# Earlier placement of ScalarE's weight splits in the mixing stage of a hybrid GLA and sliding-window encoder step

**Profile.** One profiled execution on the slowest core, in us unless ns is written; L12 is line 12 of the kernel. 1 busy time (PEld: TensorE's weight loads), 2 busy tenths in 40 slices (PEclk: granted clock), 3 DMA queues, 4 the chain that ended last, 5 costly groups with the idle time before them and its releaser, 6 DMA issues.

```text
span 727.3 us, 7897 instructions; the slowest of 8 cores (721.2 to 727.3 us)
## 1 busy us (share of the span) xinstructions
PE 703.2 (97%) x2963; PEld 514.0 (71%) x2963; DVE 414.2 (57%) x617; ACT 246.0 (34%) x313; POOL 237.1 (33%) x103
## 2 busy tenths in 40 slices
PE   8999999999999999999999899899899999999995
PEld 4788888888888888888887666676666645566663
DVE  4695554645546441121116458789852487798895
ACT  5522222222222213121223236233122334755674
POOL 0465454444444534434443444324432000000000
PEclk9999999999999999999999999999999999999998
DMA  8424322323233223332333455332747299999992
GB/s 272 143 87 126 107 87 87 114 89 87 88 90 109 80 83 102 87 102 79 99 96 120 131 173 176 114 146 87 232 133 244 77 313 336 342 313 345 325 336 113
DMA packets 32902, 113.99 MB, mean 157 GB/s; under 512 B 4320, under 2 KB 4928, under 8 KB 32864
## 3 DMA queue, kind: packets, MB, share of 16 engines
q1 hardware_dynamic: 30752, 109.81, 47.0%
q10 hardware_dynamic: 2112, 3.67, 1.7%
HBM read 112.38 MB, written 1.18 MB: 156 GB/s over the span
## 4 chain that ended last, share of the span: by engine, by line
PE 72%; DVE 11%; DMA 10%; issue 3%; ACT 2%; POOL 1%; ACTq 1%; DVEq 0%; SPq 0%
PE bank L621 70%; DMA raw<-f 7%; DMA raw<-mix 2%; DVE wL L1109 2%; DMA raw<-f1i 1%; ACT wH L948 1%; DVE A L1454 1%; POOL wL L615 1%; DVE gb L1340 1%; DVE sqsum L1122 0%; DVE small L1384 0%; DVE osHL L1142 0%; DVE glr L1282 0%; DVE hidt L1255 0%; DVE kdec L1346 0%
## 5 line engine op out<-in xcount | busy, mean ns | idle before, releaser
L615 POOL TENSOR_TENSOR wL<-raw,wH 128x1024 fp32r<-128x1024 f32 (+1 forms) x97 | 234.6, 2424 | 313.1 <-ACT wH L948 313.1
L948 ACT ACTIVATE wH<-raw 128x1024 fp32r<-128x1024 f32 (+1 forms) x167 | 172.7, 1044 | 228.7 <-PE bank L621 141.4
L621 PE MATMUL bank<-hH,wH 128*128 128x512 f32 (+2 forms) x472 | 188.6, 402 | 4.6 <-POOL wL L615 2.5
L621 PE MATMUL bank<-hL,wH 128*128 128x512 f32 (+2 forms) x472 | 183.5, 392 | 0.0
L621 PE MATMUL bank<-hH,wL 128*128 128x512 f32 (+1 forms) x464 | 181.1, 393 | 0.0
L621 PEld LDWEIGHTS bank<-hH,wH 128*128 128x128 f32 (+1 forms) x472 | 89.3, 189 | 29.1 <-issue 4.7
L621 PEld LDWEIGHTS bank<-hL,wH 128*128 128x128 f32 (+1 forms) x472 | 88.8, 188 | 22.2 <-issue 1.4
L621 PEld LDWEIGHTS bank<-hH,wL 128*128 128x128 f32 x464 | 87.9, 189 | 20.7
L1109 DVE TENSOR_TENSOR wL<-raw,wH 128x1024 fp32r<-128x1024 f32 x70 | 83.7, 1222 | 24.8 <-ACT wH L948 23.6
L621 PE MATMUL bank<-wH,hO 128*96 128x512 f32 x204 | 70.7, 428 | 0.8 <-POOL wL L615 0.5
L621 PE MATMUL bank<-hidL,wH 128*128 128x512 f32 x176 | 69.8, 396 | 0.0
(11 more groups left out here) (239 smaller groups left out, 686.6 us busy)
## 6 DMA issues: line engine op xcount, KB each, us to landing
raw<-mix SPq DMA_DIRECT2D x74, 512.0 KB, 5.7
raw<-f SPq DMA_DIRECT2D x66, 512.0 KB, 16.9
raw<-f1i SPq DMA_DIRECT2D x44, 512.0 KB, 3.6
raw<-f1o SPq DMA_DIRECT2D x16, 448.0 KB, 3.4
raw<-f1o SPq DMA_DIRECT2D x8, 512.0 KB, 3.5
xT<-x ACTq DMA_DIRECT2D x2, 512.0 KB, 7.8
xT<-x SPq DMA_DIRECT2D x2, 512.0 KB, 11.6
tab<-table ACTq DMA_DIRECT2D x1, 674.5 KB, 7.7
```

The source lines that it names most:

```text
L615: pool.tensor_tensor(low[:, 0:n], raw[RAW_SLOT[u][0]][:, 0:n], high[:, 0:n].bitcast(F32), ALU.subtract).then_inc(s_low_pool, 1)
L621: return pe.matmul(out, lhsT, rhs, start=start, stop=stop, skip_group_check=True)
L948: act.activation(wH[s][:, 0:n], raw[RAW_SLOT[u][0]][:, 0:n], ACT.Copy).then_inc(s_wH, 1)
```

**Old kernel.**

- time, median of 3: 735.88 us (733.65 to 752.01)
- the profiled execution: its time: 729.14 us
- its span, slowest core (of 721.2 to 727.3 us): 727.3 us
- TensorE busy: 703.2 us (97%)
- VectorE, ScalarE, GpSimd busy: 414.2, 246.0, 237.1 us
- chain that ended last: TensorE 72%, VectorE 11%, DMA 10%, issue 3%, ScalarE 2%, GpSimd 1%
- transfers: 113.99 MB, mean 157 GB/s

**Reference program.**

```python
def half_swiglu(x, norm_g, w_in, w_out):
    h = rmsnorm(x, norm_g)
    gate, up = jnp.split(h @ w_in, 2, axis=-1)
    return x + 0.5 * ((jax.nn.silu(gate) * up) @ w_out)

def token_mixing(x, norm_g, w_in, w_gate_up, b_gate, gla_norm_g, sinks,
                 w_br_gla, w_br_swa, w_out, state_gla=None, cache_k=None, cache_v=None):
    B, T, _ = x.shape
    h = rmsnorm(x, norm_g)
    gq, gk, gv, gr, glr, sq, sk, sv, gate_gla, gate_swa = in_projection(h, w_in)
    q, k, v, la = gla_features(gq, gk, gv, glr, w_gate_up, b_gate)
    ...  # gated linear attention (o_gla, s_gla) and windowed attention (o_swa)
    o_gla = rmsnorm(o_gla, gla_norm_g).astype(h.dtype)
    o_gla = o_gla.transpose(0, 2, 1, 3).reshape(B, T, GLA_V_W) * jax.nn.silu(gr)
    merged = jax.nn.sigmoid(gate_gla) * (o_gla @ w_br_gla) + jax.nn.sigmoid(gate_swa) * (o_swa @ w_br_swa)
    return x + merged @ w_out, s_gla, k_keep, v_keep

def macaron_layer(x, ffn1, mix, ffn2, state_gla=None, cache_k=None, cache_v=None):
    x = half_swiglu(x, *ffn1)
    x, s_gla, k_keep, v_keep = token_mixing(x, *mix, ...)
    x = half_swiglu(x, *ffn2)
    return x, s_gla, k_keep, v_keep
```

**Change tried.**

`SPLITS_AT[u]` lists the units whose high part ScalarE makes when it comes to unit u. Until now it was a fixed distance. Now a function walks over the units and puts the split of unit v at the first u at which the unit that had its pair before is multiplied (`part < u`), and, if its `raw` slot was held by a native unit, that one is done by more than `LEAD` units; at most 6 units ahead and in order, only inside the mixing stage and only for v before `U_LATE`. A split never comes later than it did (`min` with the fixed placement). The order of the other work of every engine, the slots and the loads are the same; units from `U_LATE` on keep their place.

```diff
--- before.py
+++ after.py
@@ -232,7 +232,7 @@
 RAW, RAW_GROWN = 4, (4, 3, 2, 2)
 WPARTS, WPARTS_LATE = 4, 2
 AHEAD, AHEAD_LATE, AHEAD_DVE = 3, 5, 3
-FIRST, WARM = 5, 7
+FIRST, WARM, LEAD = 5, 7, 1
 
 
 def slots(grow, none=()):
@@ -286,7 +286,35 @@
     return found
 
 
-SPLITS_AT = at_step(ahead, FIRST)
+
+
+def splits_at():
+
+
+
+    found, done = [], FIRST - 1
+    for u in range(N_UNITS):
+        now = []
+        while done + 1 < N_UNITS:
+            v = done + 1
+            part = PART_SLOT[v][1] if PART_SLOT[v] else None
+            held = RAW_SLOT[v][1]
+            if v > u + (6 if u >= U_MIX else AHEAD):
+                break
+            if u < U_LATE and v > u and (part is not None and part >= u or held in NATIVE and held >= u - LEAD
+                                         or v >= U_LATE):
+                break
+            if u >= U_LATE and v > u + AHEAD_LATE:
+                break
+            now.append(v)
+            done = v
+        found.append(now)
+    usual = at_step(ahead, FIRST)
+    step = {v: min(u, next(w for w in range(N_UNITS) if v in usual[w])) for u in range(N_UNITS) for v in found[u]}
+    return [sorted(v for v in step if step[v] == u) for u in range(N_UNITS)]
+
+
+SPLITS_AT = splits_at()
 LOWS_AT = at_step(lambda u: AHEAD_DVE, AHEAD_DVE)
 
 
```

**Predicted.** TensorE was taken to bound the mixing stage where the change acts, the transfers from 580 us on. 735.9 us less 0.5 for low parts and 0.5 for loads gave 734.9 us, range 730 to 740.

**Outcome.** Change in run time: +0.58%.

The change made the kernel slower: 740.55 us, median of 13 runs (736.04 to 747.47), against 735.34 us for the kernel before in the same comparison. The ratio is 1.0058, 95% interval 1.0037 to 1.008. The ratios are taken over the executions in which no die was slowed, so they can differ from the ratio of two medians. In a later comparison, on a chip where both dies had a mean clock of 0.99, the same two kernels took 733.13 and 730.91 us; ratio 1.0034, interval 1.0016 to 1.0051. So it is a small loss, of 2 to 5 us, where 1 us of gain was forecast.

A forecast was written before the change was run, and what follows sets the result against it.

The forecast's parts named there:

- The term of 0.5 us for low parts: Mixing stage, 460 to 580 us: earlier low parts from GpSimd save a fraction of TensorE's 2.9 us idle, about 0.5 us.
- the waits in the early part: TensorE's 2 waits for GpSimd's low parts, 2.9 us between 285 and 620 us, stay: the slot is held by a native unit.
- The term of 0.5 us for the loads: SyncE's load queue: earlier low parts free raw slots sooner, mostly behind native ones still held; given 0.5 us.
- The way to slower that was named: ScalarE waits at a split's missing transfer, delaying an exponential or tanh; one longest wait, 7.6 us, passed on gives 743.5 us.
- The 2.9 us of idle time from 460 to 580 us: TensorE's whole idle time in those 120 us of the mixing stage; an earlier low part is worth a fraction of it.

The follow-up runs named there:

- the variants of the change: The change with only its early moves, only its late moves, or the low parts of GK1 and GA0.0 held off: 740.19, 740.23, 737.23 us against 737.43.

**Why the prediction was wrong.**

It said 734.9 us, a gain of 1 us; the kernel took 740.55 us where the one before took 735.34. It was wrong in direction.

**The main cause, and the step that failed.** The prediction asked of each moved split what an earlier low part gives, and never what it takes from another engine: this cost stood at nothing in its sum. A low part is a subtraction on GpSimd, and what VectorE does at that moment matters. In the kernel before, the subtraction for the unit GA0.0 started 7.8 to 10.5 us after the start of six small additions of VectorE (the second head's). With the change it starts 4.8 to 5.2 us after it on some cores. There two other subtractions had already made the additions, 1.4 us of work, up to 4.3 us longer, so that they were still open, and a third one makes them 7.2 to 7.7 us long. In the two profiles of the kernel before none was longer than 5.7 us, in the two of the change 5 of 16 were. They stand ahead of `vtmp`, for which TensorE waits: the longest such wait went from 1.8 to 3.9 us, the mean over the cores from 0.9 to 1.6 us in one pair of profiles and from 0.5 to 1.6 us in the other.

With GpSimd made to wait for the additions before that one low part, and nothing else of the change undone, the kernel took 731.85 us, where the change took 733.13 and the kernel before 730.91 on the same chip; the mean wait for `vtmp` was 0.7 us. In the mean of the cores, 1.3 of the 1.8 us lost are back. That is the shown cause of most of the loss; the 0.5 us left are about what the kernel before shows against itself (0.4 us).

The collision itself isn't new, only its place. Before, the same subtraction lay over the third head's additions, which took 3.5 us on all 16 cores, and TensorE waited for nothing there. On the 5 cores with the longest second additions the third head's now take 1.4 us.

The Trainium skill, on the page SBUF — State Buffer, section Who interferes with whom, says that a VectorE instruction with two SBUF inputs contends with a GpSimd instruction that reads SBUF. Its section Summary: rules for kernel authors adds that the one that issues second is fully blocked until the first finishes. The trace agrees: the additions have both inputs in SBUF, and one subtraction of 2.35 us over them makes them 1.7 to 2.2 us longer, two 3.8 to 4.3 and three 5.8 to 6.3, so each costs nearly its whole length and not a share. The `vtmp` operation, with one input in PSUM, took 0.69 us throughout.

**The gains.** The term of 0.5 us for low parts was about right or too small as a wait: TensorE's wait for GpSimd's low parts from 370 to 585 us fell from 2.1 to 1.6 us in the mean of the cores, and in the later comparison from 2.35 to 1.26. The prediction had said that the waits in the early part would stay, and on most cores one of the two went. But an earlier low part collides there as well, that of GK1: VectorE's operations ahead of `vw` (`glr` 2.8 us for 0.7, on some cores also a copy, 1.8 us for 0.25) come late, and TensorE's mean wait for `vw` rose from 0.2 to 0.8 us, and in the later comparison to 1.25. So the forecast gain was there and was used up. With the low parts of both GK1 and GA0.0 held off, the wait for `vw` was back at 0.2 us and that for low parts stayed at 1.5 us. Both go back to the early moves: with only the splits before GB1.2 moved these two waits were 1.2 and 1.0 us, with only the later ones moved 2.3 and 0.2 us, as before.

The term of 0.5 us for the loads has nothing to show for it: in the later comparison they waited 2.1 us less for GpSimd and 1.9 us more for TensorE, in the mean of the cores. The reading behind it held, that a slot freed early stands behind a native one that is not. The transfers even wait longer at one place. Three of the added slots come free by VectorE's step for the fourth head (`alev`), and SyncE waited 19.7 to 21.1 us for it on the 5 cores with the longest additions, at most 17.9 us on the other 11 and on the 16 of the kernel before. What this costs later isn't separated.

**The way to slower that was named** was ScalarE, held at a transfer and late for VectorE, by up to 7.6 us. It isn't what made the loss: with ScalarE's order as in the change and two low parts held off, the kernel took 737.23 us against 737.43 for the one before. ScalarE's longest wait for a transfer stayed at 7.4 us. The way that did happen goes over GpSimd, an engine 33% busy, whose own waits and busy time gave no hint of it.

**The idle time of TensorE was read as room, not as danger.** The 2.9 us of idle time from 460 to 580 us were taken as all that could be won. But part of it was the wait for `vtmp`, 1.8 us on the slowest core. On such a core VectorE's step had no slack: on one where `vtmp` came 2.1 us later, TensorE's wait grew from 1.4 to 3.4 us.

**The clock.** On a core that waited 3.4 us the mean granted clock of 520 to 540 us fell to 0.91 from 1.00; for 529 to 531 us it was 0.50, which is 1.2 instead of 2.4 GHz. Such a fall, between 520 and 535 us, stands on 6 of the 16 cores profiled with the change and on 1 of the 16 before; all 5 cores with the longest additions, which are also those that waited 3.4 to 3.9 us, have it. But a wait of 1.8 us was enough on two others, and with GA0.0's low part held off 2 of 8 cores had it after waits of 1.5 us and less, so its share of the loss isn't separated.

**What stays open.** All waits of TensorE from 370 to 585 us together grew by 1.0 us in the mean of the cores in one pair of profiles and by 0.6 us in the other, against the 1.8 us by which a core took longer over the executions of the later comparison; a profile is one execution, and whether the lower clock behind the waits makes up the rest wasn't measured. The loss was 0.58% in the first comparison of the two kernels and 0.34% in the second; the intervals overlap. In the first, the change's profile has the clock of cores 4 to 7 at 0.90 from 600 to 700 us, where the profile of the kernel before has 1.00; from these two profiles alone die 1 would have lost 7.9 us (726.4 to 734.3). But in a later comparison on a chip with that lower clock the runs of the kernel before had it too (0.974 in the mean on cores 4 to 7, the variants of the change 0.972 to 0.974), and the change with two low parts held off took no longer than the kernel before. So it is not what the change does, but whether it makes the loss of the change larger wasn't measured. The time that the early moves cost alone isn't known either: their ratio was 1.0024 with an interval of 0.999 to 1.0057.

**What to carry to other kernels.**

An operation of GpSimd that is moved earlier is moved onto something: look up what VectorE does in its new place, count its operations with two SBUF inputs (here a copy from SBUF to SBUF was hit too, 1.8 us for 0.25), and give each collision nearly the length of GpSimd's operation, here about 2.1 us of 2.35. If TensorE already waits a little for what stands behind them, the whole of it is lost; here a wait on GpSimd that kept one operation off gave most of it back. And two profiles whose dies have different clocks are compared on the cores, or on the chip, where the clock is the same.

**What was not expected of the hardware.**

- Six additions of 96 x 32 elements and the like (the second head's), 1.38 us in all, took 1.4, 3.0 to 3.6, 5.1 to 5.7 or 7.2 to 7.7 us, and nothing between, on the 64 cores of the eight profiles: steps of about 2.1 us, as many as GpSimd's subtractions of 2.35 us caught them. Beside two subtractions without a gap (518.13 to 522.86 us) additions begun at 518.64 us ended 1.0 us after them, so at most 0.4 of the 1.38 us of work was done while both ran.
- One chip had cores 4 to 7 at a mean granted clock of 0.97 in every kernel of one comparison, the other all cores at 0.99. The kernel before took 737.43 us on the one and 730.91 us on the other.
